# Reordered tiles in a two-layer hybrid decoder trunk: transposes, chunk results, first loads and squares

### Which function is being tuned?

```python
# D_MODEL = 1024, BATCH = 8, SEQ = 2048, DEPTH = 2, D_FF = 4096
def gla_mixer(h, ...):          # 4 heads, dk 128, dv 256
    q, k, v, r, a_lr = jnp.split(h @ w_in, [...], axis=-1)
    log_a = jax.nn.log_sigmoid(a_lr @ w_a2 + b_a) / GLA_TAU
    ...
    b = jnp.cumsum(chunks(log_a, dk), axis=2)
    q_dec = q * jnp.exp(b)
    k_intra = k * jnp.exp(-b)
    k_state = k * jnp.exp(b_last - b)
    scores = where(causal, q_dec @ k_intra^T, 0)
    o_intra = scores @ v
    # per chunk: o_inter = q_dec @ state; state = state * exp(decay) + k_state^T @ v
    o = rmsnorm(o_intra + o_inter, norm_g)
    return (o * silu(r + b_r)) @ w_o

def diff_mixer(h, ...):         # 8 heads, two halves of 64, causal, Q_BLOCK = 128
    q, k, v = jnp.split(h @ w_in, 3, axis=-1)
    q = rope_partial(q, cos, sin) * (dh ** -0.5)
    k = rope_partial(k, cos, sin)
    ...
    p = jax.nn.softmax(jnp.where(mask, q @ k^T, -jnp.inf), axis=-1)
    a = p[:, :, 0] - lam * p[:, :, 1]
    o = rmsnorm(a @ v, subln_g) * (1.0 - lambda_init)
    return o @ w_o

for i in range(DEPTH):          # layer 0: gla_mixer, layer 1: diff_mixer
    h = rmsnorm(x, norm_g[i, 0]) * (1.0 + scale_t) + shift_t
    x = x + gate_t * mixer(h)
    h = rmsnorm(x, norm_g[i, 1]) * (1.0 + scale_c) + shift_c
    x = x + gate_c * (jnp.square(jax.nn.relu(h @ mlp_w1[i])) @ mlp_w2[i])
return rmsnorm(x, final_g)
```

### What does the change do?

Five parts. In attention the items of a slot get a new order (R, every other O, V, the other O and the rest, G, E4, E6, E3, E5), and the transposes T are put a slot earlier but behind the slot's value tiles. In linear attention the result of a chunk (OI) comes behind the scores and state of the next chunk (CC), and the output projections OP take banks 4, 5 and 6 by turns. At the start the third weight block waits for the first half of the second and stands behind the first norm's squares in the list, and the tiles of x wait for other blocks. The squares of the norms that GpSimd shared with ScalarE go to ScalarE alone, except for the first tile's.

```diff
--- before.py
+++ after.py
@@ -128,7 +128,7 @@
 
 def start_tiles():
 
-    out = [("L", 0), ("L", 1), ("L", 2)] + norm_squares(0, 0)
+    out = [("L", 0), ("L", 1)] + norm_squares(0, 0) + [("L", 2)]
     out += [("A", 0, 0, 0), ("A", 0, 0, 1), ("L", 3), ("A", 0, 1, 0), ("A", 0, 1, 1), ("L", 4), ("F", 0)]
     out += norm_tiles(0, 0, 8)
     out += [("a", 0), ("z", 0, 0)]
@@ -162,8 +162,8 @@
                 1: [("A", 0, 3, 0), ("A", 0, 3, 1), ("L", 6), ("A", 0, 4, 0), ("A", 0, 4, 1), ("L", 7), ("F", 1)],
                 2: [("A", 0, 5, 0), ("A", 0, 5, 1), ("L", 8)],
                 3: [("L", 9)], 4: [("L", 10)], 6: [("L", 11)]}.get(s, [])
-        mid = early + [("OI", s, 0), ("CC", s, 1), f[0]] + z0 + [("OI", s, 1), ("CC", s, 2), f[1],
-               ("OI", s, 2), ("CC", s, 3), f[2], ("OI", s, 3), ("gq", s, 0)] + z1 + [f[3], ("GS", s, 0), ("gr", s, 0),
+        mid = early + [("CC", s, 1), ("OI", s, 0), f[0]] + z0 + [("CC", s, 2), ("OI", s, 1), f[1],
+               ("CC", s, 3), ("OI", s, 2), f[2], ("OI", s, 3), ("gq", s, 0)] + z1 + [f[3], ("GS", s, 0), ("gr", s, 0),
                ("gq", s, 1), f[4], ("GS", s, 1), ("gt", s, 0), ("gr", s, 1), f[5], ("gt", s, 1), f[6], f[7]]
         mid += late + [("OP", s, d) for d in range(8)]
         if s == 7:
@@ -288,16 +288,20 @@
             put(end + 2, "E4", h, J)
             put(end + 2, "E5", h, J)
             put(end + 3, "E6", h, J)
-            put(end + 5, "T", h, J)
+            put(end + 4, "T", h, J)
     for p, n in ((0, 21), (1, 22), (2, 23)):
         put(HSLOT * (2 * p + 3) + 0, "L", n)
     put(NSLOTS + 10, "L", 24)
 
     first = slots.pop(-1)
     tiles = [("VO",)] + first[:2] + whole_sum(2, 3) + first[2:4] + [("NR", 2, 3)] + between(first[4:], norm_tiles(2, 3, 8))
-    order = {"E3": 5, "E5": 6, "T": -1}
+    order = {"R": 0, "O": 1, "V": 2, "G": 4, "E4": 5, "E6": 6, "E3": 7, "E5": 8}
     for s in range(0, max(slots) + 1):
-        items = sorted(slots.get(s, []), key=lambda e: order.get(e[0], 0))
+        items = [e for e in slots.get(s, []) if e[0] != "T"]
+        for e in [e for e in items if e[0] == "O"][1::2]:
+            items[items.index(e)] = ("O2",) + e[1:]
+        items = [("O",) + e[1:] if e[0] == "O2" else e
+                 for e in sorted(items, key=lambda e: 3 if e[0] == "O2" else order.get(e[0], 3))]
         if s < NSLOTS:
             tiles += [("SC", 2 * s), ("SC", 2 * s + 1)]
         av = [st for st in (2 * s - 2, 2 * s - 1) if 0 <= st < NSTEP]
@@ -307,6 +311,7 @@
             tiles += items
             for st in av:
                 tiles += av_tiles(st)
+        tiles += [e for e in slots.get(s, []) if e[0] == "T"]
     return tiles
 
 
@@ -334,7 +339,9 @@
         elif stage == "gla":
             if e[0] == "NS":
                 bank[e] = 7
-            elif e[0] in ("a", "z", "v", "q", "k", "r", "GS", "OP", "A", "M"):
+            elif e[0] == "OP":
+                bank[e] = 4 + e[2] % 3
+            elif e[0] in ("a", "z", "v", "q", "k", "r", "GS", "A", "M"):
                 bank[e] = n["gla"] % 2
                 n["gla"] += 1
             elif e[0] == "KT":
@@ -520,7 +527,7 @@
                 w.wait_ge(S["t2"], S["t2"].at(7, 1, 3))
 
         def by_pool(nrm, tb, k):
-            return two_squares(nrm, tb) and k % 2 == 0
+            return two_squares(nrm, tb) and k % 2 == 0 and nrm == 0 and tb == 0
 
         def pe_program():
             pe = nc.tensor
@@ -1386,6 +1393,8 @@
             def load(i):
                 if i >= NSLOT:
                     slot_free(i)
+                if i == 2:
+                    w.wait_ge(S["d_w10"], 16)
                 for half in range(2):
                     s = S["d_w%d%d" % (SLOT[i], half)]
                     part = slice(half * 4096, (half + 1) * 4096)
@@ -1493,8 +1502,12 @@
             sp.dma_start(out=waf, in_=wa_d).then_inc(S["d_wa"].sem, S["d_wa"].up())
             sp.dma_start(out=wa2f, in_=wa2_d).then_inc(S["d_wa2"].sem, S["d_wa2"].up())
             for tb in range(4):
-                if tb:
-                    w.wait_ge(S["d_w%d1" % (tb - 1)], 16)
+                if tb == 1:
+                    w.wait_ge(S["d_w11"], 16)
+                elif tb == 2:
+                    w.wait_ge(S["d_w21"], 16)
+                elif tb == 3:
+                    w.wait_ge(S["d_w01"], 32)
                 dx = S["d_x%d" % tb]
                 sp.dma_start(out=xT[:, :, cols(tb)], in_=xv[:, :, cols(tb)]).then_inc(dx.sem, dx.up())
             for e in TILES:
```

### What does the profiler show before the change?

How to read it: one execution, slowest core, us unless ns; L and a number is a source line. 1 busy time by engine, 2 the same in 40 slices (tenths; PEclk the granted TensorE clock), 3 DMA queues, 4 the chain that set the end, 5 groups by cost and what they waited for, 6 DMA issues and landing times.

```text
span 2175.2 us, 35311 instructions; the slowest of 8 cores (2162.1 to 2175.2 us)
## 1 busy us (share of the span) xinstructions
PE 1809.9 (83%) x12136; PEld 923.6 (42%) x12136; DVE 1016.4 (47%) x1726; ACT 843.9 (39%) x1398; POOL 302.9 (14%) x328
## 2 busy tenths in 40 slices
PE   0786887789999999987776877778777899999997
PEld 0332433334444444434554545445454344444443
DVE  0343434545445454454454445545545644444445
ACT  0653445653211112445444444444447531111132
POOL 1211111120000000003322232232231000000000
PEclk9997999999999999998899989999999999999998
DMA  9723222025444434040000110020020204030213
GB/s 195 161 40 60 52 44 40 1 39 83 76 70 78 85 65 72 1 78 1 1 2 1 18 24 2 1 40 2 1 40 1 39 1 73 6 66 13 39 40 116
DMA packets 20091, 96.15 MB, mean 44 GB/s; under 512 B 1472, under 2 KB 1856, under 8 KB 10704
## 3 DMA queue, kind: packets, MB, share of 16 engines
q0 software_dynamic: 10368, 75.50, 20.6%
q1 hardware_dynamic: 9552, 18.40, 2.7%
HBM read 161.01 MB, written 8.39 MB: 78 GB/s over the span
## 4 chain that ended last, share of the span: by engine, by line
PE 66%; ACT 9%; issue 9%; DVE 8%; POOL 3%; DMA 3%; DVEq 0%; ACTq 0%; POOLq 0%; SPq 0%
PE ps L579 20%; PE ps L588 20%; PE ps L642 5%; PE ps L631 4%; ACT U L910 3%; DMA xTs<-xT 2%; PE ps L678 2%; PE ps L727 2%; PE ps L660 2%; PE ps L707 2%; PE ps L602 2%; PE ps L791 1%; PE ps L570 1%; POOL U L1447 1%; DMA wsl<-wblk 1%
## 5 line engine op out<-in xcount | busy, mean ns | idle before, releaser
L579 PE MATMUL ps<-hTs,wsl 128*128 128x512 bf16 x2048 | 454.0, 382 | 5.2 <-DVE U L1106 4.0
L588 PE MATMUL ps<-U,wsl 128*128 128x512 bf16 x2048 | 449.2, 379 | 10.9 <-DVE xTs L1118 10.9
L889 ACT ACTIVATE U<-ps 128x512 f32<-128x512 f32 x256 | 151.7, 596 | 439.4 <-PE ps L579 428.9
L910 ACT ACTIVATE U<-ps 128x1024 bf16<-128x1024 f32 (+1 forms) x288 | 265.2, 974 | 124.7 <-PE ps L608 90.1
L588 PEld LDWEIGHTS ps<-U,wsl 128*128 128x128 bf16 x2048 | 199.4, 98 | 255.4 <-issue 16.8
L579 PEld LDWEIGHTS ps<-hTs,wsl 128*128 128x128 bf16 x2048 | 200.1, 98 | 247.4 <-issue 13.6
L1106 DVE SCALAR_TENSOR_TENSOR U<-ps,U 128x512 bf16<-128x512 f32 x256 | 175.8, 691 | 260.1 <-ACT U L889 259.9
L1118 DVE SCALAR_TENSOR_TENSOR xTs<-ps,modv,xTs 128x512 f32<-128x512 f32 x256 | 191.8, 750 | 202.3 <-PE ps L588 201.5
L631 PE MATMUL ps<-U 128*128 128x129 bf16 x2176 | 166.7, 231 | 50.7 <-DVE U L1204 50.6
L631 PEld LDWEIGHTS ps<-U 128*128 128x128 bf16 x2176 | 147.8, 104 | 90.6 <-issue 71.2
L642 PE MATMUL ps<-hTs,wsl 128*128 128x512 bf16 x512 | 135.4, 412 | 39.3 <-ACT U L937 39.3
(11 more groups left out here) (121 smaller groups left out, 1938.0 us busy)
## 6 DMA issues: line engine op xcount, KB each, us to landing
wsl<-wblk POOLq DMA_DIRECT2D x60, 1024.0 KB, 13.8
U<-wblk POOLq DMA_DIRECT2D x12, 1024.0 KB, 9.2
xTs<-xT SPq DMA_DIRECT2D x4, 2048.0 KB, 41.6
outT<-xTs SPq DMA_DIRECT2D x3, 2048.0 KB, 7.6
outT<-xTs SPq DMA_DIRECT2D x4, 512.0 KB, 5.9
U<-pos SPq DMA_DIRECT2D x4, 256.0 KB, 12.5
U<-cst SPq DMA_DIRECT2D x1, 256.0 KB, 3.7
U<-rw SPq DMA_DIRECT2D x1, 128.0 KB, 20.3
```

The source lines that it names most:

```text
L579: m = pe.matmul(PS[b], w1[:, k * 1024 + j * 128:k * 1024 + (j + 1) * 128], hT[:, k, cols(tb)], start=(k == 0), stop=(k == 7))
L588: m = pe.matmul(PS[b], w2[:, j * 1024 + dch * 128:j * 1024 + (dch + 1) * 128], hidb[u % 2][:, j, :], start=(j == 0), stop=(j == 7))
L889: act.activation(msqb[j % 2], PS[b], AF.Square).then_inc(S["msq"].sem, S["msq"].up(l, u, j))
L910: act.activation(pTb[st % 4][:, :, 0:wd], PSA[:, pair:pair + 2, 0:wd], AF.Exp, scale=0.125).then_inc(S["pT"].sem, S["pT"].up(st))
```

### How fast was the old version?

| what | value |
|---|---|
| time, median of 3 runs | 2175.62 us (2174.67 to 2288.68) |
| profiled execution, time / span | 2176.22 us / 2175.2 us |
| TensorE matmul busy, share of the span | 1809.9 us, 83% |
| VectorE, ScalarE, GpSimd busy | 1016.4, 843.9, 302.9 us |
| TensorE busy and granted clock, 600 to 840 us (feed-forward, layer 0) | 59.33 to 60.00 us of each 60, clock 1.00 |
| the same, 1740 to 2100 us (feed-forward, layer 1) | 60.00 us of each 60, clock 1.00 |
| the same, 60 to 540 us (linear attention) | 39.84 to 53.02 us of each 60, clock 0.83 to 1.00 |
| the same, 1020 to 1620 us (attention) | 41.35 to 50.24 us of each 60, clock 0.89 to 0.98 |
| ScalarE busy in the same windows, linear attention | 23.23 to 38.17 us of each 60 |
| TensorE's idle time ahead of its groups, 970 to 1700 us | 50.7 (L631), 42.1 (L649), 39.3 (L642), 29.4 (L678), 9.5 (L602), 5.7 us in the others |
| L910, exponentials of attention and other ScalarE work | 974 ns each, x288 |
| L849, squares of the norms on ScalarE | 627 ns each, x132 |
| chain that ended last | TensorE 66%, ScalarE 9%, issue 9%, VectorE 8%, GpSimd 3%, DMA 3% |

### What was predicted before the run?

TensorE was taken to set the pace where the change acts. Attention 85, linear attention 13 and start 4 us sum to 102 us, off 2175.6 us: about 2074 us, with 2035 to 2118 us in 8 of 10 cases.

### What happened to the run time?

Faster: a run takes 3.5% less time than it did.

| | before | after |
|---|---|---|
| time, undisturbed runs | 2174.67 to 2176.61 us | 2099.13 to 2101.52 us |
| profiled execution, time / span | 2176.22 / 2175.2 us | 2099.13 / 2098.1 us |
| ratio | | 0.9653, 95% interval 0.9631 to 0.9675 |
| from the first score tile to the last value tile of attention | 696.6 us | 611.8 us |
| the copy of transposed results, as a releaser of TensorE's waits there | 93.7 us | 27.0 us |

In some executions the cores of one die run at a lower granted clock and take longer, which lifts the plain median of the four runs after to 2205.17 us; the ratios leave out those in which one die took over 1% longer, and undisturbed cores are compared throughout. By the ratio the change takes 75.5 us off 2176.1 us.

The account below looks back on a forecast made before the run.

Parts of the forecast that it names:

- Attention, 85 us forecast: Attention stage, 970 to 1700 us: 94 us of waits gone, 24 us back elsewhere, 15 us from the clock, 85 us gained.
- All 94 us of waits for the copy: Attention: TensorE's waits for ScalarE's copy of transposed results out of PSUM, 39.9 + 39.3 + 14.5 us, taken as gone.
- 24 us as coming back elsewhere: Attention: a quarter of the 94 us expected back at the result copies and at the update and rotation tiles.
- the 15 us counted: Attention: fewer gaps should raise the granted clock, worth 15 us of about 555 us busy at 0.92.
- The mechanism: Attention: ScalarE must run two exponentials of nearly 1 us before its copy frees the bank the second item after wants.
- The result copies' wait of 50 us: Attention: 50.6 us of waits for the result copies hang on GpSimd's part of the result and stay.
- Linear attention, a gain of 13 us forecast: Linear attention, 60 to 560 us: chunk order 15 us, output banks 1 us, squares costing 3 us, net 13 us.
- 3 us of longer waits: Linear attention: 24 squares moved to an about half idle ScalarE may lengthen the norm sums' 13.3 us wait by 3 us.
- 15 us of the 25 us wait for the mask: Linear attention: issuing the next chunk's scores first gives the mask time; 15 us counted, as those scores need its bank.
- the output projections' other banks: Linear attention: separate banks for the output projections touch 3.3 us of waits, 1 us counted as gained.
- The start, 4 us forecast: Start: x's first tile, there at 50.7 us beside three weight blocks, should land some 4 us sooner beside two.

### Why the forecast of 2074 us came out 26 us too low

The range, 2035 to 2118 us, held the measured 2100 us, and so did the direction. The main cause of the gain is what the forecast named: ScalarE's copy of each transposed attention result out of PSUM stood behind exponentials in ScalarE's queue, and TensorE waited for the bank. Moving the transposes alone brought the kernel before to a ratio of 0.9657, against 0.9653 for the whole change: the other four parts cancel, with some 13 us gained at the start, 9 to 11 us by the new order of the attention items, and about 20 us lost in the linear attention. With TensorE's order untouched and only ScalarE's copy put ahead of the two exponentials the ratio was 0.9671, and the copy's share of TensorE's waits fell from 93.7 to 27.8 us.

Step by step:

- **Attention, 85 us forecast: right in sum, measured 84.7 us from the first score tile to the last value tile.** That it fits to 0.3 us is luck, as its terms were off both ways. All 94 us of waits for the copy were taken as gone and 24 us as coming back elsewhere; in fact 27 us of the wait stayed, because ScalarE now reaches some copies behind the squares and roots of another result, and only some 6 us came back. That is 61 us less idle time, where 70 had been counted. The clock gave more than the 15 us counted: busy time fell by 23.8 us for the same matmuls, at a granted clock of 0.95 instead of 0.92, a mix of the two levels 1.2 and 2.4 GHz. The Trainium skill ("TensorE: Matmul & The Clock Gate", section "HAM oscillation — how this bites in real kernels") describes the same kind of double cost where the wait is for a transfer: TensorE idles, and its next matmuls run at the lower clock. These stretches agree, with a clock of 0.92 at 167.2 us of idle time and 0.95 at 106.2 us.
- **The mechanism was told a little too simply.** The forecast named two exponentials. In one of the long waits the timeline has also squares and roots of an older result ahead of the copy, the squares waiting for GpSimd: transposes done at 1101.37 us, copy at 1104.40 us, and of these 3.0 us the exponentials are 1.6.
- **The result copies' wait of 50 us stays: right**, 50.6 us before and 50.4 after.
- **The new order of the other attention items was not priced at all.** Alone, with the transposes left behind the score tiles, it made the kernel slower, ratio 1.0167, because the same copy then held output, value, query and key projections for 111 us. With the transposes moved it takes some 9 to 11 us more off the stage.
- **Linear attention, a gain of 13 us forecast: wrong, a loss of 21 us measured** (443.5 to 464.2 us; on the mean of eight cores 18 us). This is the step that failed, in four places.
  - The squares given to ScalarE alone were priced at 3 us of longer waits, on the argument that ScalarE is about half idle. TensorE's wait for ScalarE's squares rose from 13.3 to 29.2 us, and with the squares shared with GpSimd again the ratio was 0.9595, which is 12.6 us. The squares are late because they stand behind a gate activation and its table load of 1.28 us in ScalarE's queue (a wait of 2.8 us at one norm, none with GpSimd's square), not because ScalarE is full.
  - The clock was left out of this stage's sum. Of the 20.7 us, 9.8 us are busy time for the same matmuls, at 0.91 instead of 0.94; sharing the squares again gave back 10.2 us of busy time on one core (0.91 to 0.93) and only 4.3 us of idle time.
  - The later chunk results were to save 15 us of the 25 us wait for the mask. They saved nothing, since the next scores need the mask's own PSUM bank and the next state the state's bank: 19.4 + 7.2 = 26.6 us there for 25.3 us before. With the old chunk order the ratio was 0.9640 (0.9627 to 0.9653), not distinguishable from 0.9653.
  - The first of the eight steps took 9 us longer, which the forecast had at nothing. Two causes are seen in it, and taking back either one left the step as long: with the squares on ScalarE alone and the old first loads it took 83.7 us (75.4 before), and with the squares shared and the new loads 83.8 us, where TensorE waited 7.5 to 9.6 us for the third tile of x, which the new loads issue at 64 instead of 35 us. Both were not taken back together, so that they are the whole of it is not shown. In the other seven steps sharing the squares brought the time back to that of the kernel before (362.2 us on the mean of four cores, 365.2 before, 374.2 in the changed kernel), so neither the output projections' other banks nor the chunk order costs anything that these figures show.
- **The start, 4 us forecast: right in sense, too small.** The first tile of x was there at 38.6 instead of 50.7 us, and the first projection began 13.3 us sooner. With the old loads put back the kernel lost 13.7 us by the ratios, so the lead is kept to the end. The forecast counted only the third weight block as held back (4 MB of float32 in HBM, 2 MB as it lands); the second tile of x, too, was issued at 35.0 instead of 20.7 us, and no run separates the two. The Trainium skill ("DMA: Bandwidth & Descriptors", section "Issuing engines are not separate DMA queues") says that transfers started by different engines run on the same 16 DMA engines and interleave; with the DMA engines busy for 0.97 of the first 60 us before, and x landing 12 us sooner with fewer transfers beside it, the trace agrees.

In sum: 102 us had been counted; the attention gave 85, the start 13, the linear attention took back 21 and the first feed-forward stage 1, which makes 76 us.

### What carries over to other kernels?

A PSUM bank is held until its reader comes to it in its own queue, so where one list orders all engines, put a tile whose result is short and soon needed where its reader has just finished its long instructions. An engine that is half idle on average can still be late: look for the waits that already end at it, and for what stands ahead in its queue, before giving it another's work. Putting one load off for the sake of another moves a wait, so look for where the one put off is first read. And a wait for a result moved away from its reader is only gone if the next user of the same bank comes later too.

### What did the hardware show that was not expected?

A slower engine was the better place. One square takes 1.04 us on GpSimd and 0.63 us on ScalarE, yet giving ScalarE all of them cost 12.6 us. In the timeline GpSimd, with nothing ahead of it, had the first square of a norm done 5.8 us before TensorE came to it, while ScalarE reached the same square only behind a gate activation, and TensorE waited 2.8 us. The Trainium skill ("Perfetto Trace Analysis", section "Optimizing GPSIMD Operations") advises other engines than GpSimd where possible, as it is generally slower; the time of one instruction agrees, the time of this kernel does not, and the measurement decides.
